# Expert steps on three sides: units of 32 rows, 20 steps instead of 24, and one scatter a step into a table of two parts

## The edit

Rows now come in units of 32. A step still takes 128 rows: side 0 holds pairs of units (64 rows of one expert), sides 1 and 2 one unit each. Each side has three matrices, so nine places of 2 MB are held instead of six. An expert's units are put on side 0 in pairs until its 20 places are full (an odd unit is paired with an empty one while room is left); the other units fill side 1, then side 2. The table of sums has a second part, which starts at zero: a token's second expert is added there, so one scatter of 128 rows serves a step. At the end both parts are read and added, three tiles on VectorE and five on GpSimd. The places of the two reads are those of the gate and up matrices, so the reads wait for the last step's gate and up. Large tensors begin at multiples of 128 bytes, not 64.

```diff
-BLOCK = 64
-STEPS = -(-((1024 * 2 + NE * (BLOCK - 1)) // BLOCK) // 2)
-NB = 2 * STEPS
-NROWS = NB * BLOCK
+UNIT = 32
+UNITS = (1024 * 2 + NE * (UNIT - 1)) // UNIT
+STEPS = -(-UNITS // 4)
+SIDE_OF = (0, 0, 1, 2)
+SIDES = 3
+NB = SIDES * STEPS
 LOGITS = NG + NE
-SCRATCH_2 = {"k_all": (MH, P, S), "hn": (1024, 1024), "sums": (1024 + 128, 1024), "hidden": (FFC, 7, P, 512)}
+SCRATCH_2 = {"k_all": (MH, P, S), "hn": (1024, 1024), "sums": (2 * 1024 + 128, 1024), "hidden": (FFC, 7, P, 512)}
 NO_TOKEN = 2048.0
 INT_SCRATCH = ()
 
...
         start = -(-self.nc.sbuf_base // 32) * 32
-        if start % 64 != 0:
-            self.nc.alloc_sbuf_tensor(f"{name}_before", [P, 8], F32)
-            start += 32
+        if start % 128 != 0:
+            self.nc.alloc_sbuf_tensor(f"{name}_before", [P, (128 - start % 128) // 4], F32)
+            start += 128 - start % 128
         self.starts[name] = start
...
     before_route(k, E)
+    E.wait_ge(S_.rt_pool.at("zero"))
+    for t in range(NT):
+        nc.sync.dma_start(k.d["sums"][at(NT + t), :], k.scratch[:]).then_inc(*S_.zeros_out.dma())
...
 def pool_route(k):
     before_route(k, k.pool)
+    k.nc.gpsimd.memset(k.scratch[:], 0.0).then_inc(*k.S.rt_pool.up("zero"))
...
+def dve_pair_experts(k):
+
+    S_, E, V = k.S, k.dve, k.place
+    v, counts = k.nc.vector, k.ps[4][:, 0:NE]
+    units, halves = V.size[:, 0], V.size[:, 1]
+    E.wait_ge(S_.rt_pe.at("counts"))
+    v.tensor_scalar(units, counts, 1.0 / UNIT, (UNIT - 1) / UNIT - 0.5 + 0.5 / UNIT, ALU.mult, ALU.add).then_inc(*E.up())
+    v.tensor_scalar(halves, counts, 0.5 / UNIT, 0.5 * (UNIT - 1) / UNIT - 0.5 + 0.25 / UNIT, ALU.mult, ALU.add).then_inc(*E.up())
+    E.wait_ge(E.last)
...
+    v.scalar_tensor_tensor(V.odd, halves, -2.0, units, ALU.mult, ALU.add).then_inc(*E.up())
+    v.tensor_tensor_scan(V.so_far[:, 0], k.c(K_ONE, NE), units, 0.0, ALU.mult, ALU.add).then_inc(*E.up())
+    E.wait_ge(E.last)
+    v.tensor_tensor_scan(V.so_far[:, 1], k.c(K_ONE, NE), V.odd, 0.0, ALU.mult, ALU.add).then_inc(*E.up())
+    E.wait_ge(E.last)
+    v.tensor_scalar(V.pairs, V.so_far[:, 1], V.so_far[:, 0, NE - 1:NE], float(4 * STEPS), ALU.add, ALU.is_le).then_inc(*E.up())
+    E.wait_ge(E.last)
+    v.tensor_tensor(V.pairs, V.pairs, V.odd, ALU.mult).then_inc(*E.up())
+    E.wait_ge(E.last)
+    v.tensor_tensor(V.pairs, V.pairs, halves, ALU.add).then_inc(*E.up())
+    E.wait_ge(E.last)
+    v.tensor_tensor_scan(V.paired, k.c(K_ONE, NE), V.pairs, 0.0, ALU.mult, ALU.add).then_inc(*E.up())
+    E.wait_ge(E.last)
+    v.tensor_scalar_min(V.pair_end[:, 1:], V.paired, float(STEPS)).then_inc(*E.up())
+    E.wait_ge(E.last)
+    v.tensor_tensor(V.paired, V.pair_end[:, 1:], V.pair_end[:, 0:NE], ALU.subtract).then_inc(*E.up())
+    v.tensor_scalar_mul(V.pair_at, V.pair_end[:, 0:NE], float(2 * UNIT)).then_inc(*E.up())
...
+    E.wait_ge(E.last)
+    v.tensor_tensor_scan(V.rest_end[:, 1:], k.c(K_ONE, NE), V.rest, 0.0, ALU.mult, ALU.add).then_inc(*E.up())
+    v.tensor_scalar_add(V.shift, V.shift, -float(PAIR_ROWS)).then_inc(*E.up())
+    E.wait_ge(E.last)
+    v.scalar_tensor_tensor(V.shift, V.rest_end[:, 0:NE], float(UNIT), V.shift, ALU.mult, ALU.subtract).then_inc(*E.up())
+
...
+    dve_pair_experts(k)
+    by_tile = lambda ap: spread(ap.unsqueeze(2), P, NE, NT)
+    rank = k.ps[6][:, 0:P].rearrange("p (e t) -> p e t", t=NT)
+    E.wait_ge(S_.rt_pe.at("before"))
+    v.tensor_tensor(V.beyond, rank, by_tile(V.limit), ALU.is_ge).then_inc(*E.up())
+    v.tensor_tensor(V.first, rank, by_tile(V.pair_at), ALU.add).then_inc(*E.up())
+    E.wait_ge(E.last)
+    v.tensor_tensor(V.beyond, V.beyond, by_tile(V.shift), ALU.mult).then_inc(*E.up())
+    E.wait_ge(E.last)
+    v.tensor_tensor(V.first, V.first, V.beyond, ALU.add).then_inc(*E.up())
     E.wait_ge(E.last)
     v.tensor_tensor(V.big, R.hot, spread(V.first.rearrange("p e t -> p t e").unsqueeze(2), P, NT, 2, NE), ALU.mult).then_inc(*E.up())
...
+    v.tensor_scalar(V.single, V.dest, float(PAIR_ROWS), None, ALU.is_ge).then_inc(*E.up())
+    v.tensor_scalar(V.third, V.dest, float(PAIR_ROWS + SINGLE_ROWS), None, ALU.is_ge).then_inc(*E.up())
+    E.wait_ge(E.last)
+    v.scalar_tensor_tensor(V.dest, V.single, -float(PAIR_ROWS), V.dest, ALU.mult, ALU.add).then_inc(*E.up())
+    v.tensor_scalar(V.width, V.single, -float(UNIT), float(2 * UNIT), ALU.mult, ALU.add).then_inc(*E.up())
+    v.scalar_tensor_tensor(V.below, V.single, 2.0, V.third, ALU.mult, ALU.add).then_inc(*E.up())
+    v.tensor_scalar_add(V.single, V.single, 1.0).then_inc(*E.up())
+    E.wait_ge(E.last)
+    v.scalar_tensor_tensor(V.dest, V.third, -float(SINGLE_ROWS), V.dest, ALU.mult, ALU.add).then_inc(*E.up())
+    E.wait_ge(E.last)
+    v.tensor_tensor(V.twice, V.dest, V.single, ALU.mult).then_inc(*E.up())
+    E.wait_ge(E.last)
+    v.tensor_scalar(V.in_blk, V.twice, 0.5 / UNIT, 0.25 / UNIT - 0.5, ALU.mult, ALU.add).then_inc(*E.up())
     E.wait_ge(E.last)
     v.tensor_scalar_add(V.in_blk, V.in_blk, MAGIC).then_inc(*E.up())
...
-    A = Area(k.arena, 18432 + NT * D)
+    words = lambda first, n_: k.arena[:, first:first + n_]
     ring = k.weights.rearrange("p a b -> p (a b)")
-    V.w = {"gate": [k.arena[:, (2 + c) * n:(3 + c) * n] for c in range(2)], "up": [ring[:, c * n:(c + 1) * n] for c in range(2)],
-           "down": [k.arena[:, c * n:(c + 1) * n] for c in range(2)]}
+    V.w = {"gate": [words(2 * n, n), words(3 * n, n), words(5 * n, n)], "up": [ring[:, 0:n], ring[:, n:2 * n], words(6 * n, n)],
+           "down": [words(0, n), words(n, n), words(4 * n, n)]}
+    A = Area(k.arena, 7 * n)
     V.xg = [A.take(D) for _ in range(2)]
+    V.ys = [A.take(D) for _ in range(2)]
     V.x = [A.take(KC, P) for _ in range(2)]
     V.sg, V.su = [A.take(D_EXP) for _ in range(2)], A.take(D_EXP)
     V.h = A.take(4, P)
-    V.ys = [A.take(D) for _ in range(2)]
+    assert A.at == 36864
+    V.sum = shaped(words(2 * n, NT * D), (NT, D))
+    V.second = [words(5 * n + t * D, D) for t in range(NT)]
...
 def sides(s):
 
-    return (1, 0) if s == 0 else (0, 1)
+    return (1, 2, 0) if s == 0 else (0, 1, 2)
 
...
-        E.wait_ge(first_arrived(k, what).at())
+        E.wait_ge(first_arrived(k, what).at(), S_.sums_out.at(NT - 1))
     rows = k.d[f"expert_w_{what}_2"][0].rearrange("e (p k) n -> (e p) (k n)", p=P)
     for c in sides(s):
         b = c * STEPS + s
...
-def scattered(k, c):
-    return k.S.rows_out0 if c == 0 else k.S.rows_out1
-
-
-def pool_scatter(k, s, c):
+def scattered(k):
+    return k.S.rows_out
+
+
+def pool_scatter(k, s):
 
     S_, E, V = k.S, k.pool, k.ex
     E.wait_ge(S_.ex_act.at("ys", s))
-    if c == 1:
-        E.wait_ge(scattered(k, 0).at(s))
-    elif s > 0:
-        E.wait_ge(scattered(k, 1).at(s - 1))
+    if s > 0:
+        E.wait_ge(scattered(k).at(s - 1))
     else:
-        E.wait_ge(S_.place_dve.at("sum rows"), S_.sums_out.at(NT - 1))
-    k.nc.gpsimd.indirect_dma_start(out=k.d["sums"], out_offset=bass.IndirectOffsetOnAxis(ap=k.place.sum_i[0:BLOCK, c, s:s + 1], axis=0),
-                                   in_=V.ys[s % 2][at(c, BLOCK)], in_offset=None, compute_op=ALU.add).then_inc(*scattered(k, c).dma(s))
+        E.wait_ge(S_.place_dve.at("sum rows"), S_.sums_out.at(NT - 1), S_.zeros_out.at())
+    k.nc.gpsimd.indirect_dma_start(out=k.d["sums"], out_offset=bass.IndirectOffsetOnAxis(ap=k.place.sum_i[:, s:s + 1], axis=0),
+                                   in_=V.ys[s % 2], in_offset=None, compute_op=ALU.add).then_inc(*scattered(k).dma(s))
...
         if s > 0:
-            pool_scatter(k, s - 1, 0)
+            pool_scatter(k, s - 1)
         if s + 1 < STEPS:
             pool_load(k, "up", s + 1)
-        if s > 0:
-            pool_scatter(k, s - 1, 1)
...
 def pe_pair(k, what, s, bank, left, blocks, a=0):
 
-    w = [shaped(k.ex.w[what][c], (4, D) if what == "down" else (KC, D_EXP)) for c in range(2)]
+    w = [shaped(m, (4, D) if what == "down" else (KC, D_EXP)) for m in k.ex.w[what]]
     n = w[0].shape[1]
     for b in blocks:
-        for c in range(2):
-            i = k.nc.tensor.matmul(bank[at(c, BLOCK), :], left[:, b, at(c, BLOCK)], w[c][:, b, at(a, 512)], start=b == 0, stop=b == n - 1)
+        for c in range(4):
+            i = k.nc.tensor.matmul(bank[at(c, UNIT), :], left[:, b, at(c, UNIT)], w[SIDE_OF[c]][:, b, at(a, 512)], start=b == 0, stop=b == n - 1)
     return i
 
 
...
 
-    S_, E = k.S, k.sp
-    E.wait_ge(scattered(k, 1).at(STEPS - 2))
+    S_, E, V = k.S, k.sp, k.ex
+    E.wait_ge(scattered(k).at(STEPS - 2), S_.ex_pe.at("gate", STEPS - 1, 1), S_.ex_pe.at("up", STEPS - 1, 1))
     for t in range(NT):
-        k.nc.sync.dma_start(k.x2[:, t, :], k.d["sums"][at(t), :]).then_inc(*token_rows(k, t).dma())
+        k.nc.sync.dma_start(V.sum[:, t, :], k.d["sums"][at(t), :]).then_inc(*token_rows(k, t).dma())
+        k.nc.sync.dma_start(V.second[t], k.d["sums"][at(NT + t), :]).then_inc(*token_rows(k, t).dma())
...
+
+
+def pool_second(k, t):
+
+    S_, E, V = k.S, k.pool, k.ex
```

(146 more changed lines are left out.)

## The program it belongs to

```python
def hierarchical_moe(hn, rg_w, rg_b, re_w, re_b, w_gate, w_up, w_down):
    # group by argmax, then the two best of its 4 experts, each with a weight
    expert_id = g_sel[:, None] * EXPERTS_PER_GROUP + e_idx     # (1024, 2)
    gate = g_w[:, None] * e_w
...
    def expert_block(args):          # w_gate, w_up: 1024 x 512; w_down: 512 x 1024
        xb, e = args
        return (jax.nn.silu(xb @ w_gate[e]) * (xb @ w_up[e])) @ w_down[e]
...
    ys = ys * row_gate[:, None]
    out = jnp.zeros((n_tok, dm)).at[row_tok].add(ys)
...
        h = h + ffn
    return rms_norm_2(h, final_norm_g)
```

## Baseline

| quantity | before |
|---|---|
| time, median of 3 runs | 3407.91 us (3403.38 to 3408.37) |
| profiled execution | 3409.45 us |
| its span | 3408.2 us |
| TensorE busy over the span | 3309.9 us, 97% |
| VectorE, ScalarE, GpSimd busy | 1994.6, 1312.5, 422.5 us |
| expert matmuls (line 4737), moving data in the arena | 1536 records, 342.5 us busy |
| expert matmuls (line 4737), moving data in the weight ring | 768 records, 170.0 us busy |
| expert loads by block number (line 4674) | 144 issues on GpSimd, 1.0 us each |
| adding scatters (line 4692) | 46 issues, 66.6 us busy, 61.5 us idle before them |

### One profiled run, no edit

One profiled execution on the slowest core, in us unless ns is written; L12 is line 12 of the kernel. 1 busy time (PEld: TensorE's weight loads), 2 busy tenths in 40 slices (PEclk: granted clock), 3 DMA queues, 4 the chain that ended last, 5 costly groups with the idle time before them and its releaser, 6 DMA issues. The chain is left out here.

```text
span 3408.2 us, 42219 instructions
## 1 busy us (share of the span) xinstructions
PE 3309.9 (97%) x16359; PEld 2298.0 (67%) x16359; DVE 1994.6 (59%) x3768; ACT 1312.5 (39%) x2263; POOL 422.5 (12%) x529
## 2 busy tenths in 40 slices
PE   8999999999999999999999999999999988999998
PEld 4777558688888877775686888888865673333333
DVE  3877876877757667778767665676675752000002
ACT  3555433555543345553335555433512521111111
POOL 0111110000000001111100000000100003444443
PEclk9999999999999999999999999999999998999999
DMA  6111652455665551116423445655400327787634
GB/s 241 35 43 44 211 199 81 164 174 176 211 238 195 207 203 37 44 53 230 169 93 130 155 148 203 240 190 171 163 15 26 119 114 294 271 306 244 196 93 124
DMA packets 278836, 532.54 MB, mean 156 GB/s; under 512 B 46608, under 2 KB 125144, under 8 KB 272492
## 3 DMA queue, kind: packets, MB, share of 16 engines
q1 hardware_dynamic: 247260, 405.90, 34.3%
q0 software_dynamic: 29920, 123.28, 10.9%
q10 hardware_dynamic: 1456, 0.66, 0.1%
HBM read 618.85 MB, written 118.49 MB: 216 GB/s over the span
## 5 line engine op out<-in xcount | busy, mean ns | idle before, releaser
L230 PE MATMUL psum<-arena_r,arena_r 128*128 128x512 f32 (+1 forms) x4916 | 1165.3, 389 | 10.1 <-DVE arena L2617 5.0
L230 PEld LDWEIGHTS psum<-arena_r,arena_r 128*128 128x128 f32 x4916 | 921.1, 188 | 199.5 <-issue 14.2
L230 PE MATMUL psum<-arena 128*128 128x128 f32 (+7 forms) x2946 | 607.6, 366 | 2.4 <-DVE arena L2627 1.3
L230 PEld LDWEIGHTS psum<-arena 128*128 128x128 f32 (+1 forms) x2946 | 398.9, 192 | 168.0 <-issue 117.1
L4737 PE MATMUL psum<-arena 128*64 128x512 f32 x1536 | 342.5, 598 | 7.5 <-DMA arena<-in_expert_w_gate,be_i 6.0
L2562 ACT ACTIVATE arena_r<-arena 128x1024 fp32r<-128x1024 f32 x192 | 192.3, 1052 | 328.1 <-PE psum L230 305.1
L2777 DVE TENSOR_TENSOR arena_r<-arena,arena_r 128x1024 fp32r<-128x1024 f32 x192 | 225.8, 1220 | 130.9 <-ACT arena_r L2562 130.9
L273 POOL TENSOR_SCALAR stat<-stat 128x1 f32<-128x1 f32 (+2 forms) x104 | 29.6, 285 | 1915.5 <-ACT arena L1100 663.7
L4869 DVE TENSOR_TENSOR arena<-arena,psum 128x512 f32<-128x512 f32 x24 | 16.5, 688 | 426.5 <-PE psum L4737 426.5
L4737 PEld LDWEIGHTS psum<-arena 128*64 128x64 f32 x1536 | 109.7, 138 | 216.8 <-issue 213.1
L238 PEld LDWEIGHTS psum<-const,arena 128*128 128x128 f32 (+1 forms) x1439 | 167.3, 152 | 122.8 <-issue 80.4
(11 more groups left out here) (482 smaller groups left out, 4258.9 us busy)
## 6 DMA issues: line engine op xcount, KB each, us to landing
tmp_hidden<-arena SPq DMA_DIRECT2D x224, 256.0 KB, 2.0
arena<-tmp_hidden SPq DMA_DIRECT2D x112, 512.0 KB, 4.5
arena<-in_w_mlp_down SPq DMA_DIRECT2D x96, 512.0 KB, 6.2
arena<-in_w_ada SPq DMA_DIRECT2D x36, 1024.0 KB, 6.6
weight_ring<-in_w_mlp_up SPq DMA_DIRECT2D x32, 1024.0 KB, 5.6
tmp_x_res<-arena SPq DMA_DIRECT2D x32, 512.0 KB, 5.3
arena<-tmp_x_res SPq DMA_DIRECT2D x24, 512.0 KB, 8.3
arena<-in_w_in SPq DMA_DIRECT2D x4, 2048.0 KB, 14.8
```

The source lines that it names most:

```text
L230: i = self.nc.tensor.matmul(out, lhs, rhs, start=start and n == 0, stop=stop and n == len(pairs) - 1, skip_group_check=read_between)
```

## A guess before measuring

The prediction took TensorE to set the pace in the expert stage. Four steps fewer remove 93 us and 32 us are given back, 61 us less: 3347 us, 8 times in 10 between 3320 and 3385 us.

## Measured

The kernel now needs 1.5% less time.

| quantity | before | after |
|---|---|---|
| time, median | 3408.14 us (3403.38 to 3409.94) | 3356.23 us (3354.07 to 3358.07) |
| profiled span | 3408.2 us | 3352.8 us |
| start to the first read of the counts (the placement begins) | 2806.21 us | 2802.47 us |
| counts read to first gate matmul | 21.26 us | 31.19 us |
| first gate matmul to first combine matmul (the steps) | 555.48 us, 24 steps | 482.44 us, 20 steps |

The ratio of the times is 0.9849, 95% interval 0.9837 to 0.9861: 52 us less. The lower four rows are read from the timelines of the two profiled executions and add up to the difference of the spans: -3.74 + 9.93 - 73.04 + 11.45 = -55.4 us.

A forecast was written before the change was run, and what follows sets the result against it.

The forecast's parts named there:

- Step time unchanged, 93 us for four steps: Expert stage: four 32-column tiles overlap, so a step stays near 23 us and four steps fewer remove 93 us.
- The strongest way to the other side: Expert-stage matmuls: four tiles overlap only two and two; each step some 21 us more, time about 3770 us; slower overall 0.08.
- The longer placement, 5 us: Ahead of the placement: about twenty more small VectorE operations, at 0.17 us plus a gap, cost 5 us.
- Two matrices a kind to wait for at first, 7 us at the gate: First step: two matrices a kind must come instead of one; the second 2 MB adds 7 us to the gate.
- New waits in the steps, 3 us in the first and 10 us in all others: Steps: perhaps 3 us after the first gate; loads for three sides in 20 steps, not 24, about 10 us.
- The end, 7 us because 8 MB are read instead of 4: End: reading 8 MB of sums at 300 GB/s needs 27 us, which passes the old combine by 7 us.
- The terms given back: Placement, first step's matrices, new waits and the end: estimated costs on the same path, 32 us together.
- Zeroing the second part of the table: Second table of sums: zeroing lies beside busy TensorE and costs nothing.

## Looking back

### Why the prediction was right, and where its sum was off

**The main cause is the number of steps.** The kernel became 52 us faster because four steps of about 22.65 us are gone. An undisturbed step takes 22.64 us after and 22.67 us before, so the same 128 rows in four column tiles of 32 cost TensorE what they cost in two of 64. With 24 steps and all else as in the new kernel, the steps took 81 us longer and the time was 3444.4 us in a single run, which is 38 us above the kernel before. The rest of the change, taken together, costs time.

**Step time unchanged, 93 us for four steps: right.** I had read it from 256 matmuls of 32 columns in another stage, 28 ns apiece where one alone takes 273 ns; the size comes out as 4 x 22.67 = 90.7 us, since the 23.1 us I used had 11.4 us of waits in all 24 in it. The Trainium skill, page "TensorEngine Tiling (Array Packing)", section "Theoretical Speedup", gives a factor of up to four for 32 columns; this case agrees, with groups of four records starting 0.43 us apart as groups of two did, where one record over all 128 columns takes 0.44 us (32 of them in 14.00 us in the combine before). The strongest way to the other side, tiles that overlap only two and two, would have shown as steps some 21 us longer, and did not occur.

**The longer placement, 5 us: right.** From reading the counts to the block numbers it took 10.95 us before and 15.47 us after, 4.5 us more, for some 26 more VectorE operations, most of 0.17 us and many of them overlapping.

**Two matrices a kind to wait for at first, 7 us at the gate: nearly.** From the block numbers to the first gate matmul it took 10.3 us before and 15.7 us after, 5.4 us more.

**New waits in the steps, 3 us in the first and 10 us in all others: mis-sized, 18 us instead of 13.** The steps exceed 24 x 22.67 us by 11.4 us before, and 20 x 22.65 us by 29.4 us after. With no load behind the first step they fell by 19.5 us, so these are matrices that arrive late, not the tiles or the scatter. The kernel then took 3341.12 us, 15 us less: part came back at the end, which went from 36.7 to 40.5 us. Two things were missed. A late matrix costs more than its wait: one that was 4.29 us late made its step 8.1 us longer, as TensorE's granted clock was 0.61 in the 5 us in which the wait ended and 0.71 in the next 5. And the last step, for which next to nothing was loaded before (33 GB/s from 3350 to 3380 us), now has a down matrix to load, with little TensorE work between the issue and its use: 4.46 us of wait and 2.8 us of slower matmuls.

**The end, 7 us because 8 MB are read instead of 4: the wrong reason, and 11.5 us.** This is the step that failed: it put the eight additions at nothing. With both parts read but not added, the end took 26.2 us, 1 us more than before, and with the additions 36.7 us, so the read alone does not set the end, and the additions cost 10.5 us. They cost it behind the read: the sums could be read only from 3308.56 us on, 9.4 us after the issue of the second last scatter, and GpSimd's first addition waited for them until 3322.30 us. Whether a shorter read would have made the additions cheaper was not tried. VectorE needs 1.22 us for each of its three, and GpSimd 2.35 us for each of its five; GpSimd does two of them before the first reciprocal root that VectorE waits for (3.71 us), and while GpSimd adds, VectorE's scaling takes 2.97 to 3.37 us instead of 1.28 us.

**The sum.** The terms given back were 32 us in the forecast and 4.5 + 5.4 + 18.0 + 11.5 = 39.4 us in the profile; with 90.7 us for the steps that leaves 51.3 us, and 51.9 us were measured. So the forecast came 9 us too low: some 2 us of it in the steps, 7 us in what is given back. The last two terms are one stretch cut at the first combine matmul, and only their sum is firm: the last step's late down matrix, 7.3 us of the 18.0, lies beside the chain that ended last (scatter, read, additions), not on it. The profiled executions differ by 55.4 us, since all ahead of the placement ended 3.7 us earlier in the one after. The counts were read at 2806.21 us before, at 2802.47 us after, and between 2805.78 and 2808.89 us in three further kernels made from the new one (nothing loaded behind the first step, 24 steps, no additions), whose edits hardly touch what lies ahead of that point; so I take these microseconds as spread between executions. Zeroing the second part of the table, forecast to cost nothing, shows no cost beyond this spread. The new alignment of memories was not tried alone.

### What to carry to other kernels

When a stage's step costs the same full or empty, count its steps first: finer units pay if four narrow column tiles run in the time of two wide ones, and the price is paid at both ends of the stage. Look for places where the shorter stage removes slack that hid loads, above all in the last step. Additions moved to GpSimd were not free here: they held up VectorE's scaling, which has two inputs in SBUF, and the reciprocal roots that GpSimd itself had to deliver. Look also at what an addition at the end has to wait for: here it stands behind a read, and the read behind a scatter.

### What the runs showed of the hardware

VectorE's scaling all but stood still during GpSimd's additions, rather than sharing with them. The scaling that began at 3328.19 us beside an addition from 3328.14 to 3330.47 us ended at 3331.56 us, 1.09 us behind the addition's end; the next, at 3332.68 us, ended at 3335.65 us, again 1.09 us behind the end of an addition at 3334.56 us. Alone it takes 1.28 us. GpSimd waited in turn: a small operation that began at 3330.56 us, while the scaling still ran, ended at 3331.61 us, after 1.05 us, where 0.18 us is usual. VectorE's additions of a PSUM operand were not held: a pair from 3335.57 us took 1.27 us with a GpSimd addition from 3336.29 us beside it. The Trainium skill, page "SBUF — State Buffer", section "SBUF: two separate sides", says that an operation of VectorE with two inputs in SBUF and one of GpSimd that reads SBUF share a pair of ports, which the one that starts first locks for its whole instruction, while the other one blocks fully; the trace agrees, with 1.09 us left behind the addition's end both times.

In the 5 us in which a wait of 4.29 us ended, the granted clock was 0.61, and in the next 5 us 0.71, between TensorE's levels of 1.2 and 2.4 GHz; the groups of four records started 0.86 us apart, twice the usual distance, for about 5 us after TensorE had stood idle.
